# Splitting a conditioning projection between the first stage and the retention units of a decoder-block kernel

### What is the reference?

```python
mod = (jnp.dot(jax.nn.silu(c), w_ada[l]) + b_ada[l])[:, None, :]      # c: (8, 1024), w_ada: (1024, 6144)
sh1, sc1, g1, sh2, sc2, g2 = jnp.split(mod, 6, axis=-1)
h = rmsnorm(x, norm_mix[l]) * (1.0 + sc1) + sh1
proj = jnp.dot(h, w_in[l])
...                      # rotary positions, retention (4 heads), differential attention (4 heads)
merged = jax.nn.sigmoid(gate_r) * ret_out + jax.nn.sigmoid(gate_d) * diff_out
x = x + g1 * jnp.dot(merged, w_out[l])
h2 = rmsnorm(x, norm_ffn[l]) * (1.0 + sc2) + sh2
y = hierarchical_moe(h2, ...)                                         # 32 experts, top 2
x = x + g2 * y
return rmsnorm(x, norm_final)
```

### What does the change do?

Of the 12 pieces of the modulation four stay in the first stage, with a buffer and a PSUM bank each, and 16 columns are turned there instead of 64. The diff-norm and router-bias rows come by broadcast loads instead of TensorE products, and norm_mix by a load of single elements. The other 4096 columns become 16 products of 256 columns, each put behind the six projection pieces of one of the units 2 to 17 as a seventh piece of the same ring of three PSUM banks. GpSimd issues their weight loads (two buffers) and stores their rows to memory. The merge stage loads the rows and columns and folds in norm_ffn itself.

```diff
+        modT = M.sb(es, [128, 32], F32, "modT")
+        scol_bf = M.sb(es, [128, 8], BF16, "scol_bf")
...
-                pb = [M.ps(ph, [128, 512], F32, "pb") for _ in range(2)]
+                nmix = M.sb(ph, [128, 8], F32, "nmix")
+                modrow = M.sb(ph, [1, 2 * D], F32, "modrow")
+                auxrow = M.sb(ph, [1, 2 * D], F32, "auxrow")
+                wst = [M.sb(ph, [128, 8, 512], BF16, "wada") for _ in range(4)]
+                pm = [M.ps(ph, [1, 512], F32, "pmod") for _ in range(4)]
+                pT = M.ps(ph, [128, 16], F32, "pT")
...
                     @block.sync
...
+                        sp.dma_start(out=nmix[:], in_=aux_d[0, 6 * D:7 * D].rearrange("(c p) -> p c", p=128),
+                                         allow_slow_non_contiguous=True).then_inc(
+                            aux_ld.sem, aux_ld.up())
+                        sp.dma_start(out=dnb[:], in_=aux_d[0:1, 9 * D:9 * D + 256].partition_broadcast(128)).then_inc(
+                            aux_ld.sem, aux_ld.up())
+                        sp.dma_start(out=rbb[:], in_=aux_d[0:1, 9 * D + 256:AUXN].partition_broadcast(128)).then_inc(
+                            aux_ld.sem, aux_ld.up())
                         sp.dma_start(out=wrt[:], in_=w_rt.rearrange("(kc p) n -> p kc n", p=128)).then_inc(
-                            const_ld.sem, const_ld.up())
-                        sp.dma_start(out=ccol[:], in_=c_d).then_inc(c_ld.sem, c_ld.up())
...
-                        sp.wait_ge(row_done.sem, row_done.at(1))
-                        sp.wait_ge(a2row_done.sem, a2row_done.at(1))
-                        sp.dma_start(out=mod_d, in_=modrow[:]).then_inc(mod_st.sem, mod_st.up())
-                        sp.wait_ge(mod_st.sem, mod_st.at(1))
 
                     @block.gpsimd
                     def _(pool):
-                        for j in range(12):
-                            if j >= 3:
-                                pool.wait_ge(mod_full.sem, mod_full.at(j - 2))
-                            pool.dma_start(out=wst[j % 3][:], in_=w_ada_v[:, :, j * 512:(j + 1) * 512]).then_inc(
-                                wada_ld[j % 3].sem, wada_ld[j % 3].up())
+                        for j in range(4):
+                            pool.dma_start(out=wst[j][:], in_=w_ada_v[:, :, j * 512:(j + 1) * 512]).then_inc(
+                                wada_ld[j].sem, wada_ld[j].up())
...
                         pe.wait_ge(scol_done.sem, scol_done.at(1))
-                        for j in range(12):
-                            pe.wait_ge(wada_ld[j % 3].sem, wada_ld[j % 3].at(j // 3 + 1))
-                            if j >= 2:
-                                pe.wait_ge(mod_read.sem, mod_read.at(j - 1))
+                        for j in range(4):
+                            pe.wait_ge(wada_ld[j].sem, wada_ld[j].at(1))
                             for k in range(8):
-                                ins = pe.matmul(pm[j % 2][:], lhsT=scol_bf[:, k:k + 1], rhs=wst[j % 3][:, k, :],
+                                ins = pe.matmul(pm[j][:], lhsT=scol_bf[:, k:k + 1], rhs=wst[j][:, k, :],
                                                 start=(k == 0), stop=(k == 7))
                             ins.then_inc(mod_full.sem, mod_full.up())
-                        pe.wait_ge(row_done.sem, row_done.at(1))
-                        for j in range(64):
+                        pe.wait_ge(ones_done.sem, ones_done.at(1))
+                        for j in range(16):
+                            if j % 4 == 0:
+                                pe.wait_ge(mod_read.sem, mod_read.at(j // 4 + 1))
                             ins = pe.matmul(pT[:, j:j + 1], lhsT=modrow[:, j * 128:(j + 1) * 128], rhs=ones_row[:, 0:1],
...
-                        v.wait_ge(const_ld.sem, const_ld.at(9))
+                        v.wait_ge(const_ld.sem, const_ld.at(8))
...
-                        v.wait_ge(aux_ld.sem, aux_ld.at(1))
-                        for j in range(12):
+                        v.wait_ge(aux_ld.sem, aux_ld.at(5))
+                        for j in range(4):
                             v.wait_ge(mod_full.sem, mod_full.at(j + 1))
-                            v.tensor_tensor(out=modrow[:, j * 512:(j + 1) * 512], in0=pm[j % 2][:],
+                            v.tensor_tensor(out=modrow[:, j * 512:(j + 1) * 512], in0=pm[j][:],
                                             in1=auxrow[:, j * 512:(j + 1) * 512], op=ALU.add).then_inc(
                                 mod_read.sem, mod_read.up())
-                        v.wait_ge(mod_read.sem, mod_read.at(12))
-                        v.tensor_copy(modrow[:, 6 * D:], auxrow[:, 6 * D:]).then_inc(row_done.sem, row_done.up())
+                        v.tensor_scalar(out=dnb[:], in0=dnb[:], scalar1=1.0 - LAMBDA_INIT, scalar2=None, op0=ALU.mult).then_inc(
+                            st.sem, st.up())
                         v.wait_ge(turn_full.sem, turn_full.at(1))
-                        v.tensor_copy(modT[:], pT[:]).then_inc(st.sem, st.up())
...
-                        v.scalar_tensor_tensor(out=A1[:], in0=modT[:, 8:16], scalar=1.0, in1=modT[:, 48:56],
-                                               op0=ALU.add, op1=ALU.mult)
-                        v.scalar_tensor_tensor(out=A2[:], in0=modT[:, 32:40], scalar=1.0, in1=modT[:, 56:64],
-                                               op0=ALU.add, op1=ALU.mult)
-                        v.scalar_tensor_tensor(out=modrow[:, 4 * D:5 * D], in0=modrow[:, 4 * D:5 * D], scalar=1.0,
-                                               in1=modrow[:, 7 * D:8 * D], op0=ALU.add, op1=ALU.mult).then_inc(
-                            a2row_done.sem, a2row_done.up())
-                        for i, (dst, off, n, mul) in enumerate(spread):
-                            v.wait_ge(bc_full.sem, bc_full.at(i + 1))
-                            if mul is None:
-                                v.tensor_copy(dst, pb[i % 2][:, 0:n]).then_inc(bc_read.sem, bc_read.up())
-                            else:
-                                v.tensor_scalar(out=dst, in0=pb[i % 2][:, 0:n], scalar1=mul, scalar2=None,
-                                                op0=ALU.mult).then_inc(bc_read.sem, bc_read.up())
+                        v.tensor_copy(modT[:, 0:16], pT[:]).then_inc(st.sem, st.up())
+                        v.wait_ge(st.sem, st.at(st.n))
+                        v.scalar_tensor_tensor(out=A1[:], in0=modT[:, 8:16], scalar=1.0, in1=nmix[:],
+                                               op0=ALU.add, op1=ALU.mult).then_inc(st.sem, st.up())
...
+                wst = [M.sb(ph, [128, 8, 256], BF16, "wada") for _ in range(2)]
+                bada = [M.sb(ph, [1, 256], F32, "bada") for _ in range(2)]
+                mrow = [M.sb(ph, [1, 256], F32, "mrow") for _ in range(2)]
...
-                NU, NP, AHEAD = 4 * NG, 6, 6
...
+                slots = []
+                for u in range(NU):
+                    slots += [(u, s) for s in range(NP)]
+                    if MOD0 <= u < MOD0 + NMOD:
+                        slots.append((u, NP))
+                slot_of = {us: i for i, us in enumerate(slots)}
...
+
+                        def load_ada(m):
+                            c0 = 2 * D + m * 256
+                            if m >= 2:
+                                pool.wait_ge(mod_out.sem, mod_out.at(m - 1))
+                            pool.dma_start(out=wst[m % 2][:], in_=w_ada_v[:, :, c0:c0 + 256]).then_inc(
+                                wada_ld[m % 2].sem, wada_ld[m % 2].up())
+                            pool.dma_start(out=bada[m % 2][:], in_=aux_d[:, c0:c0 + 256]).then_inc(
+                                wada_ld[m % 2].sem, wada_ld[m % 2].up())
+
+                        def store_mod(m):
+                            pool.wait_ge(mod_out.sem, mod_out.at(m + 1))
+                            pool.dma_start(out=mod_d[:, 2 * D + m * 256:2 * D + (m + 1) * 256], in_=mrow[m % 2][:]).then_inc(
+                                mrow_st[m % 2].sem, mrow_st[m % 2].up())
...
                         for u in range(NU + 2):
                             if 1 <= u <= NU:
                                 root_o(u - 1)
+                            if u < 2:
+                                load_ada(u)
+                            if MOD0 < u <= MOD0 + NMOD:
+                                store_mod(u - 1 - MOD0)
+                                if u + 1 - MOD0 < NMOD:
+                                    load_ada(u + 1 - MOD0)
...
-                                idx = u * NP + s
+                                idx = slot_of[(u, s)]
                                 p = pP[idx % 3]
                                 if idx >= 3:
-                                    u2, s2 = (idx - 3) // NP, (idx - 3) % NP
+                                    u2, s2 = slots[idx - 3]
                                     if s2 < 2:
                                         pe.wait_ge(t1_done.sem, t1_done.at(2 * u2 + s2 + 1))
```

(89 more changed lines are left out.)

### What did one profiled run look like?

How to read it: one execution, slowest core, us unless ns; L and a number is a source line. 1 busy time by engine, 2 the same in 40 slices (tenths; PEclk the granted TensorE clock), 3 DMA queues, 4 the chain that set the end, 5 groups by cost and what they waited for, 6 DMA issues and landing times. The chain is left out here.

```text
span 3960.6 us, 52166 instructions; the slowest of 8 cores (3846.6 to 3960.6 us)
## 1 busy us (share of the span) xinstructions
PE 2675.0 (68%) x14792; PEld 1449.4 (37%) x14792; DVE 1929.0 (49%) x3791; ACT 1424.3 (36%) x2958; POOL 961.3 (24%) x993
## 2 busy tenths in 40 slices
PE   2458878477768768878709989757740799889500
PEld 0323434244534434444404434334420354445200
DVE  3147777477757657667601111155660232223366
ACT  0034444267747747757601111122310222222211
POOL 0111111100110011011102222212217344435487
PEclk7579999799989989989959999878865899999755
DMA  7697786769988989979997999643415988799698
GB/s 114 90 140 136 137 140 116 123 127 157 164 122 148 142 134 154 153 141 149 150 208 152 185 184 203 120 122 131 137 45 198 316 294 291 236 306 346 206 308 265
DMA packets 607737, 692.12 MB, mean 175 GB/s; under 512 B 452578, under 2 KB 502882, under 8 KB 583138
## 3 DMA queue, kind: packets, MB, share of 16 engines
q0 software_dynamic: 114192, 333.58, 39.4%
q1 hardware_dynamic: 465764, 238.28, 30.5%
q10 hardware_dynamic: 27504, 116.93, 9.3%
HBM read 753.01 MB, written 259.56 MB: 256 GB/s over the span
## 5 line engine op out<-in xcount | busy, mean ns | idle before, releaser
L1088 ACT ACTIVATE P<-pS 128x1024 bf16<-128x1024 f32 (+7 forms) x640 | 557.4, 874 | 298.1 <-PE pS L1023 117.2
L1042 PE MATMUL pO<-dv,AT 128*128 128x256 bf16 x2112 | 361.2, 288 | 109.0 <-DMA AT<-P 101.2
L997 PE MATMUL pA<-hTg,Wd 128*128 128x512 bf16 x1024 | 310.5, 400 | 154.8 <-DVE t L1122 105.3
L1023 PE MATMUL pS<-dkT,dqT 128*128 128x512 bf16 (+3 forms) x1088 | 333.2, 380 | 24.2 <-ACT P L1088 23.2
L1149 DVE SCALAR_TENSOR_TENSOR P<-P,ratio 128x1024 bf16<-128x1024 bf16 (+4 forms) x320 | 334.3, 1094 | 15.0 <-DVE ratio L1144 0.5
L1042 PEld LDWEIGHTS pO<-dv,AT 128*128 128x128 bf16 x2112 | 205.1, 103 | 232.7 <-issue 141.1
L1295 DVE TENSOR_TENSOR m<-pp,sg 128x512 f32<-128x512 f32 x64 | 44.3, 691 | 445.5 <-ACT sg L1282 289.0
L587 PE MATMUL pP<-Wr,hT 128*128 128x512 bf16 x1024 | 241.9, 391 | 0.0
L1842 DVE TENSOR_TENSOR act<-pU,sgt 128x512 bf16<-128x512 f32 x95 | 65.7, 692 | 355.2 <-PE pU L1762 211.2
L1270 PE MATMUL pp<-hg,Wg 128*128 128x512 bf16 x1024 | 231.5, 379 | 0.0
L1752 PE MATMUL pG<-W,xT 128*128 128x512 bf16 x760 | 189.6, 395 | 30.5 <-DMA W<-wb_eg,widx 27.2
(11 more groups left out here) (229 smaller groups left out, 5060.0 us busy)
## 6 DMA issues: line engine op xcount, KB each, us to landing
ypad_d<-yblk ACTq DMA_DIRECT2D x95, 512.0 KB
wb_eg<-w_exp_gate POOLq DMA_DIRECT2D x32, 1024.0 KB, 11.7
hTg<-hT_d ACTq DMA_DIRECT2D x32, 1024.0 KB
wb_eu<-w_exp_up POOLq DMA_DIRECT2D x32, 1024.0 KB, 10.3
wb_ed<-w_exp_down POOLq DMA_DIRECT2D x32, 1024.0 KB, 12.8
xpad_d<-zt SPq DMA_DIRECT2D x24, 1024.0 KB
xb<-xpad_d SPq DMA_DIRECT2D x95, 256.0 KB
xt<-x ACTq DMA_DIRECT2D x32, 512.0 KB
```

What stands on the lines that cost most here:

```text
L997: ins = pe.matmul(p[:], lhsT=W[:, k, s * 128:(s + 1) * 128], rhs=hTg[n % 2][:, k, :], start=(k == 0), stop=(k == 7))
L1023: ins = pe.matmul(p[:, b0 * 128:(b0 + nb) * 128], lhsT=q, rhs=dkT[:, c, k0:k0 + nb * 128], start=True, stop=True)
L1042: ins = pe.matmul(pO[j % 2][:, 0:256], lhsT=AT[j % 3][:, kb, :], rhs=dv[:, (g % KR) * 4 + kb % 4, :], start=(kb == 0), stop=(kb == nkb(j) ...
L1088: act.activation(out=P[j % 3][:, c, ch * 1024:ch * 1024 + w], in_=pS[N % 2][:, 0:w], func=AF.Exp, scale=sc_scale, accum_out=lsum[j % 3][:, ...
```

### How long did it take before?

| | |
|---|---|
| time, median of 3 | 3942.54 us (3913.64 to 3956.54) |
| profiled execution, its own time | 3962.11 us |
| span of its slowest core (the others from 3846.6) | 3960.6 us |
| PE busy | 2675.0 us, 68% |
| DVE busy | 1929.0 us, 49% |
| ACT busy | 1424.3 us, 36% |
| POOL busy | 961.3 us, 24% |
| PE busy in tenths, 40 slices of 99 us | 2458878477768768878709989757740799889500 |
| granted TensorE clock in tenths, same slices | 7579999799989989989959999878865899999755 |
| mean granted clock of the 8 cores | 0.834 to 0.852 |

### Did it help?

Change in run time: +3.2%.

The changed kernel takes 4057.85 us (median of 10, 4039.25 to 4193.8) against 3939.21 us before (median of 10). The ratio is 1.0315, 95% interval 1.0274 to 1.0357: about 124 us slower. The profiled execution took 4045.3 us, the span of its slowest core is 4043.7 us.

What follows compares the result with a forecast made beforehand. It took transfers and one-row work to bound the kernel where the change acts. From 3942 us, minus 79 (first stage), plus 104 (retention) and 5 (merge), it summed to 3972 and predicted 3970 us, between 3890 and 4040.

Steps and rivals of the forecast that it cites:

- the term of 104 us for retention: Retention: per unit 7.5 + 0.9 + 2.5 - 3.5 = 7.4 us, times 14 units, gives 104 us lost.
- the wait for a load: Retention: TensorE waits 7.5 us in each of 14 units for a late product's load.
- That step of the prediction: Retention, from the third product on: GpSimd issues the load, about 449.5, in the turn TensorE uses it, ready at 449.2.
- The size of one wait: Retention: one load alone, with latency, bias row and issue, takes 7 to 8 us; six queued took 4.9 us each.
- The products themselves: Retention: 8 matmuls of 256 columns take 0.9 us a product; 16 products cost 14 us.
- The clock: Retention: after each long wait TensorE's clock is low, charged at 2.5 us a unit.
- The waits that the long wait hides: Retention: existing waits for krow and hT, with their slow matmuls and small gaps, shrink by some 3.5 us a unit.
- The first stage: First stage: four pieces instead of twelve and 16 columns turned instead of 64 end it about 79 us earlier.
- The merge stage: Merge: scattered loads lie beside its long weight load and cost 5 us.
- The rival that ends faster: Retention: loads land within 3 us of need, existing waits absorb that; about 3882 us; faster by over 1% had 0.2.

### Why was the prediction wrong in its time?

The prediction was 3970 us, within 3890 to 4040; the kernel took 4057.85 us. Slower by over 1% was its likeliest outcome, at 0.43. The sum was 3942 - 79 + 104 + 5, and the term of 104 us for retention is what failed: retention grew by 184 us. Inside that term the mis-sized part is the wait for a load, put at 7.5 us in each of 14 units, 105 us in all. TensorE waited 158 to 201 us a core (median 185), 80 us more, as much as the whole miss of retention. The other parts missed by 12 or 13 us each, and these two cancel. The products and the slow clock behind the waits were put at 48 us, and TensorE was busy for 36 us longer in the stage. The other waits were to shrink by 49 us, and TensorE's idle time apart from the load waits fell by 36.

**The main cause of the slowdown** is that GpSimd issues the load for a late product in the turn in which TensorE uses it. TensorE waits 158 to 201 us a core for those loads. Issuing the same loads one turn earlier, into the same two buffers, took 125 of the 184 us away (retention 751.9 to 626.5 us; 80 to 152 us core by core) and brought the time back from a ratio of 1.032 to one of 0.996. That step of the prediction was right. It came from the issue order in the code, from the time at which VectorE has the mean that GpSimd waits for, and from the time at which TensorE ends its six pieces. In a common turn of the changed kernel GpSimd begins the issue at 317.53, and TensorE is ready at 317.2.

**The size of one wait: right in most turns, wrong in three.** I had 7 to 8 us, from six loads of the same bytes at 4.9 us each in a queue. In most turns it is 7 to 9 us. In three units, 7, 11 and 15, it is 17 to 42 us on nearly every core. With the conversions of expert weights (casting transfers of 1 MB on GpSimd's queue) moved behind the late products the long waits were gone and retention fell by 48 us (30 to 63 us core by core). I had counted each load as alone in its queue. The conversions were plain to see in the same loop, at every second turn, with a median of 11.3 us from issue to landing before; a load behind one that is still in flight was left out of the sum. It would not have been enough to add 11 us: with the late loads in the stage a conversion in those turns took 18 to 50 us to land.

**The loads' own traffic: not priced at all.** I charged the wait, the products and the clock, and nothing for moving 16 MB more (as float32) through DMA engines that retention already kept 0.71 to 0.87 busy (shares of four stretches from 300 to 700 us before). With the loads early, so that nobody waits for them, retention is still 46 us longer than with 14 of the 16 left out (626.5 against 580.1). Some of that is a lower granted clock on several cores with the early loads; on the four cores whose clocks compare, it is 27 to 51 us. The cost turns up as late transposes and late row stores. With the conversions moved away as well it is 24 us (603.8 against 580.1), which doesn't differ clearly from the 46. So the 184 us are, if one takes things away one after the other: 125 for the late issue, the long waits among it, 46 for the loads' traffic with the clock lost beside it, 12 for the products. How much of the traffic's cost the changed kernel itself paid is not known, since a transpose that is late there can hide behind a wait for a load.

**The products themselves: right.** I had 0.9 us each, 14 us in all. One without a wait took 1.03 us, and with the products kept and the loads left out, retention was 12 us longer than before.

**The clock: right in kind, too large in size.** I had 2.5 us a wait. With a wait ahead of it the product took 1.87 us, and 1.03 with none. Of the eight matmuls of 256 columns behind it, five to eight are at 0.42 us each instead of 0.27. On cores 0 to 3, TensorE was busy in retention for 442 to 449 us in the changed kernel and for 420 to 426 us in the one with 14 of the 16 loads left out. That is 22 us, or an estimated 1.6 us for each of 14 waits.

**The waits that the long wait hides: put too high.** I had 3.5 us a unit, 49 us in all, with their slow matmuls and gaps. TensorE's idle time apart from the load waits went from 159 to 123 us (medians of the cores), 36 us less.

**The first stage: 72 us instead of 79.** The quarter of the turning came out (6.95 us). But VectorE began its tables at 41.54 instead of 30.23 us, as the positions landed later. Ahead of them stand three new small loads in SyncE's queue and a fourth weight load beside them; which of these it is was not tried. Part of that loss came back because the last additions and broadcasts were gone too.

**The merge stage: no cost.** I had given the scattered loads at its start 5 us. Merge and output took 968.5 us against 977.7.

**The rival that ends faster** (about 3882 us) needed loads that land within 3 us of TensorE's need. None of those issued in the turn of their use came near it: a common one takes 6.8 us from issue to use.

### What carries over to other kernels?

When work moves from a stage of its own into the units of a pipeline, read in which turn its transfer is issued and in which turn it is used. Put the two on one timeline. If they fall in the same turn, the whole latency is paid each time, in this kernel 7 to 8 us where the work was 0.9. Then look for what else the same engine issues in the turns before: a long transfer in every second turn made some of the waits two to five times as long. And price the bytes too, where the DMA engines are already busy: even issued in good time, these loads cost 27 to 51 us of a stage of 568.

### What did the runs show of the hardware?

- Of the DMA transposes of tokens on SyncE's queue, eight in ten held it for at most 4 us in the kernel before (longest 12.6 us). One held it for 25.59 us in the changed kernel, when a casting transfer of 1 MB of bfloat16 was issued on GpSimd's queue at the same moment and a casting load was just landing. The transposes behind it then held the queue for another 8 us each. In the kernel before, with a conversion at 439.76 and a transpose at 440.10 but no such load, the transpose took 1.78 us, and behind the last late load of the changed kernel such transposes took 1.2 to 2.6 us again. Why the two together with a load cost so much more was not settled: in another turn of the same core, with the same three issued at nearly the same distances, the transpose took 10.63 us.
- The conversions took 35.1 us and 32.1 us from issue to landing in two such turns, against a median of 11.3 us before. In a stretch around the end of the first (353 to 366 us) the DMA engines' busy share was counted as 1.24 while they moved 104 GB/s. In the kernel before, from 300 to 400 us, they moved 144 GB/s at a share of 0.80. The Trainium skill, DMA: Bandwidth & Descriptors, section Queues, rings and completion order, says that SyncE and ScalarE each own a row of rings on the same 16 DMA engines, and that each engine takes packets in turn from the rows that have work for it. The runs agree in that casting loads on GpSimd's queue changed the times on SyncE's, from 1.2 to 2.6 us a transpose to 10 to 44 us beside a conversion.
- TensorE's granted clock was not always 0.50 or 1.00. In the kernel with the early loads it stood at 0.81 for 426 us of the retention stage on one core and not at all on two others. What chose the cores was not looked into.
